# Where the weight sums of a seven-product feed-forward are made, and where they are kept

### Which function is being tuned?

```python
proj = hp @ w_in[l]
dn_o, conv_new, S_new = deltanet_mixer(proj, ...)
sw_o, k_rows, v_rows = swa_prompt(proj, ...)
...
h = layer_norm(DEEP_ALPHA * h + mix @ w_o, ln1_g, ln1_b)
f = jnp.square(jax.nn.relu(h @ w_ff1)) @ w_ff2      # 1024 -> 4096 -> 1024
return layer_norm(DEEP_ALPHA * h + f, ln2_g, ln2_b)
```

### What was edited?

The raw sums are no longer made in block 0. GpSimd makes those of `w_ff1` during the projections, three half sets (128x256 tiles) in each unit; those of `w_ff2` are made in the middle stage, one half set on GpSimd and one on VectorE in each token tile. Each half set is loaded from DRAM, summed in place and stored in a new DRAM buffer `raw_sums`. In the feed-forward every part that is split comes through a ring of four raw buffers, sums from `raw_sums`. The split sums of `w_ff1` are stored in block 0 as before; those of `w_ff2` are split in block 0, split again in block 1 and stored there. Block 2 loads all of them.

```diff
+def weight_sums(engine, done, before, parts):
+
+    a11, a12, a21, a22 = parts
+    engine.tensor_tensor(a22, a21, a22, ALU.add).then_inc(done, 1)
+    engine.tensor_tensor(a21, a11, a21, ALU.subtract).then_inc(done, 1)
+    engine.wait_ge(done, before + 1)
+    engine.tensor_tensor(a11, a22, a11, ALU.subtract).then_inc(done, 1)
+    engine.wait_ge(done, before + 3)
+    engine.tensor_tensor(a12, a12, a11, ALU.subtract).then_inc(done, 1)
...
+def sets_of(u):
+
+    if not u.loop:
+        return [WeightSet(0, k, False) for k in range(2)] if u.n == 1 else []
+    return [WeightSet(u.pair * 3 - 2 + (3 * u.offset + k) // 2, (3 * u.offset + k) % 2, True) for k in range(3)]
...
+        def next_set(n):
+
+            if n.reaches(2):
+                sp.wait_ge((sums.out0, sums.out1)[n.half_set], n.row * 16)
+            sp.dma_start(ahead[:, n.half_set, :, :], weight_set("w_ff", n.row, n.half_set)).then_inc((sums.in0, sums.in1)[n.half_set], 16)
+            if n.reaches(1):
+                store_set(n.before())
+
+        def store_set(n):
+            sp.wait_ge(sums.done, n.row * 8 + n.half_set * 4 + 4)
+            sp.dma_start(weight_set("raw_sums", n.row, n.half_set), ahead[:, n.half_set, :, :]).then_inc((sums.out0, sums.out1)[n.half_set], 16)
...
+            for n in sets[0:1]:
+                next_set(n)
             if conv_unit:
                 store_state(u)
+            for n in sets[1:2]:
+                next_set(n)
             if conv_more:
                 load_conv(u.plus(2))
+            for n in sets[2:3]:
+                next_set(n)
             store_row(u, conv_unit)
...
+        store_set(WeightSet(PAIRS - 1, 1, False))
+        for out in (sums.out0, sums.out1):
+            sp.wait_ge(out, 16 * PAIRS)
         load(Tile(AB_UNIT // 2, 2, False))
...
+        def sum_set(n):
+            pool.wait_ge((sums.in0, sums.in1)[n.half_set], n.row * 16 + 16)
+            weight_sums(pool, sums.done, n.row * 8 + n.half_set * 4, [ahead[:, n.half_set, part, :] for part in range(4)])
...
+        with pool.Fori(1, CONV_UNITS // 2) as i:
+            for k in range(2):
+                low(Tile(i, k + 2, True))
+                for n in sets_of(Tile(i, k, True)):
+                    sum_set(n)
...
+    def is_sum(n):
+        return n % PARTS in SUM_PARTS
+
+    def is_hidden(n):
+        return ORDER[n // PARTS % GROUPS][0] == "hidden"
+
     def split_here(n):
-        return n < PER or n % PARTS in RAW_PARTS
+        return n < PER or not is_sum(n) or n < 2 * PER and not is_hidden(n)
+
+    def stored_here(n):
+        return is_sum(n) and n // PER == (0 if is_hidden(n) else 1)
...
         def load_ring(n):
-            g, s = n // PARTS % GROUPS, n % PARTS
             r, fill = ring(n)
-            before = [i for i in range(PER, n) if i % PARTS in RAW_PARTS and RINGS[i] == RINGS[n] - 4]
-            sp.wait_ge(w_lo_done, SPLITS[before[0]] if before else SPLITS[tile(0, "out", 7, 0, PARTS - 1)])
-            sp.dma_start(raw[r][:, :], io["w_ff"][g, (0, 0, 0, 0, 1, 3)[s]]).then_inc(raw_in[r], 16)
+            if RINGS[n] >= 4:
+                sp.wait_ge(w_lo_done, RINGS[n] - 3)
+            kind, i = wanted(n)
+            if is_sum(n):
+                src = io["raw_sums"][kind, i, {T2: 0, B22: 1, T3: 2, T1: 3}[n % PARTS]]
+            else:
+                src = io["w_ff"][kind, i, {B11: 0, B21: 1, T4: 3}[n % PARTS]]
+            sp.dma_start(raw[r][:, :], src).then_inc(raw_in[r], 16)
...
-            if n + AHEAD >= PER and n + AHEAD < ALL and (n + AHEAD) % PARTS in RAW_PARTS:
+            if n + AHEAD < ALL and split_here(n + AHEAD):
                 load_ring(n + AHEAD)
-            if b == 0:
-                if s in SUM_PARTS:
-                    sp.wait_ge(w_lo_done, SPLITS[n])
-                    store_sums(n)
-                if s == PARTS - 1 and g + 2 < GROUPS:
-                    load_set(g + 2)
-            elif s in SUM_PARTS:
-                if n < PER + PARTS:
-                    for r in range(W_SLOTS):
-                        sp.wait_ge(sum_moved[r], 32 * STORED[r])
+            if stored_here(n):
+                store_sums(n)
+            if not split_here(n):
                 load_sums(n)
...
-            if b == 0:
-                if s == 1:
-                    sums(g, 3)
-                if s in (1, 2, 3) and g + 1 < GROUPS:
-                    sums(g + 1, s - 1)
-            else:
+            if b:
...
+        def load_set(t, half):
+
+            if half or t.reaches(2):
+                sp.wait_ge(sums.out0, sums_in(t, half) - 32)
+            for part, rows in ((0, upper_rows), (2, lower_rows)):
+                sp.dma_start(rows[:, :, :], weight_set("w_ff", t, part, half)).then_inc(sums.in0, 16)
+
+        def store_set(t, half):
+            sp.wait_ge(sums.done, sums_before(t, half) + 4)
+            for part, rows in ((0, upper_rows), (2, lower_rows)):
+                sp.dma_start(weight_set("raw_sums", t, part, half), rows[:, :, :]).then_inc(sums.out0, 16)
...
                 if n:
                     load_lanes(n)
+                    store_set(t, 0)
             load_z(t)
             if m2:
                 load_front(m2)
+            if n and t.reaches(1):
+                load_set(t, 1)
             if t.reaches(2):
                 store_rows(t.plus(-2))
                 store_cols(t.plus(-2))
             if t.reaches(1):
                 load_res(t)
+            if n and t.reaches(1):
+                store_set(t, 1)
...
             if m2:
                 load_attention(m2)
+                load_set(n, 0)
...
             place_pair(t)
+            if chain and n:
+                dve.wait_ge(sums.in0, sums_in(t, 1))
+                weight_sums(dve, sums.done, sums_before(t, 1), sum_parts)
             if chain:
                 residual(p, 1)
...
                 if n:
                     set_lanes(n)
+                    pool.wait_ge(sums.in0, sums_in(t, 0))
+                    weight_sums(pool, sums.done, sums_before(t, 0), sum_parts)
                     small_inverses(n)
```

More of the change, by code:

```diff
@@ L398, in project_stage @@
     gate_in = m.sb("gate_in", [40, 2])
+    ahead = m.sb("ahead", [P, 2, 4, SUM_COLS])
+    sums = Sums(*(Memory(nc, ctx, "ahead").sem(name) for name in ("in0", "in1", "out0", "out1", "done")))
     taps_in = [m.sem(f"taps_in{p}") for p in range(2)]
@@ L577, in low @@
                                ALU.subtract).then_inc(w_lo_done, 1)
+        def sum_set(n):
+            pool.wait_ge((sums.in0, sums.in1)[n.half_set], n.row * 16 + 16)
+            weight_sums(pool, sums.done, n.row * 8 + n.half_set * 4, [ahead[:, n.half_set, part, :] for part in range(4)])
         low(Tile(1, 1, False))
-        with pool.Fori(2, SK_UNIT // 2) as i:
+        for n in sets_of(Tile(0, 1, False)):
+            sum_set(n)
[3 more added lines that the diff above has]
+                for n in sets_of(Tile(i, k, True)):
+                    sum_set(n)
+        with pool.Fori(CONV_UNITS // 2 + 1, SK_UNIT // 2) as i:
             for k in range(2):
@@ L717, in project_stage @@
     return Rest(sync, tensor, gpsimd, scalar, vector, banks, wide, m.sems, (product_done, UNITS * HB), (product_done, (UNITS - 1) * HB),
-                (evacuated, (UNITS - 1) * (HB + 1)), (w_lo_done, UNITS), row_out, 16 * (UNITS - 1), persistent, raw_room, passed)
+                (evacuated, (UNITS - 1) * (HB + 1)), (w_lo_done, UNITS), row_out, 16 * (UNITS - 1), persistent, raw_room, passed,
+                sums, [(sem, 16 * TILES // 2) for sem in x_in + h_out] + [(taps_in[0], 16 * CONV_UNITS)])
 Feed = namedtuple("Feed", "sync tensor gpsimd scalar vector sems")
-Rest = namedtuple("Rest", "sync tensor gpsimd scalar vector banks wide sems product_done odd_done evacuated weights_done row_out row_end room raw_room passed")
+Rest = namedtuple("Rest", "sync tensor gpsimd scalar vector banks wide sems product_done odd_done evacuated weights_done row_out row_end room raw_room passed sums loaded")
 PAIRS, CHUNKS2, GROUPS = 16, 8, 32
@@ L728 @@
 PARTS = 7
-RAW_PARTS, SUM_PARTS = (0, 4, 5), (1, 2, 3, 6)
+SUM_PARTS = (1, 2, 3, 6)
 LN_TILES, TOK = 6, 116
@@ L814, in made_by, with moves, source_of, wanted @@
         return 2 * n + half + 1
+    def is_sum(n):
+        return n % PARTS in SUM_PARTS
+    def is_hidden(n):
+        return ORDER[n // PARTS % GROUPS][0] == "hidden"
     def split_here(n):
-        return n < PER or n % PARTS in RAW_PARTS
+        return n < PER or not is_sum(n) or n < 2 * PER and not is_hidden(n)
+    def stored_here(n):
+        return is_sum(n) and n // PER == (0 if is_hidden(n) else 1)
+    def moves(n):
+        return stored_here(n) or not split_here(n)
+    def source_of(n):
+        return n % PER if is_hidden(n) else PER + n % PER
+    def wanted(n):
+        kind, k, mm = ORDER[n // PARTS % GROUPS]
+        return (0, k) if kind == "hidden" else (1, 2 * k + mm)
     def splits(n):
@@ L823, in mlp_stage @@
     SPLITS = [splits(n) for n in range(ALL)]
```

(37 more changed lines are left out.)

79 lines of the change are left out of this document (41 added, 38 removed).

### What does the profiler show before the change?

One profiled execution on the slowest core, in us unless ns is written; L12 is line 12 of the kernel. 1 busy time (PEld: TensorE's weight loads), 2 busy tenths in 40 slices (PEclk: granted clock), 3 DMA queues, 4 the chain that ended last, 5 costly groups with the idle time before them and its releaser, 6 DMA issues. The chain is left out here.

```text
span 2908.9 us, 51210 instructions
## 1 busy us (share of the span) xinstructions
PE 2615.3 (90%) x18020; PEld 2462.0 (85%) x18020; DVE 1870.7 (64%) x3655; ACT 1124.0 (39%) x2584; POOL 1181.3 (41%) x1695
## 2 busy tenths in 40 slices
PE   5899999987999999986888888878999987999994
PEld 5799999976888888875788888868999977999994
DVE  6643420025666666765888888886766777757765
ACT  4322241124444444443444444433433434334331
POOL 4200003032555555544556565563333245333323
PEclk9899999997999999997999999999999998999997
DMA  5322233233444344423655555556666665666662
GB/s 196 122 98 71 71 87 95 70 125 117 114 114 112 112 112 111 110 72 124 226 193 198 199 192 195 202 176 219 221 216 217 221 199 196 221 218 220 219 199 83
DMA packets 344129, 455.50 MB, mean 157 GB/s; under 512 B 90792, under 2 KB 181096, under 8 KB 341112
## 3 DMA queue, kind: packets, MB, share of 16 engines
q1 hardware_dynamic: 324360, 450.74, 47.8%
q10 hardware_dynamic: 19584, 2.36, 0.5%
HBM read 316.10 MB, written 136.89 MB: 156 GB/s over the span
## 5 line engine op out<-in xcount | busy, mean ns | idle before, releaser
L1097 POOL TENSOR_TENSOR c_w_lo<-c_raw,c_w_hi 128x512 fp32r<-128x512 f32 x416 | 578.1, 1401 | 785.8 <-ACT c_w_hi L1176 784.7
L1176 ACT ACTIVATE c_w_hi<-c_raw 128x512 fp32r<-128x512 f32 x416 | 257.2, 626 | 602.0 <-issue 218.6
L129 PE MATMUL a_inv<-c_x,c_w_hi 128*128 128x348 f32 (+1 forms) x896 | 296.9, 331 | 29.7 <-DVE c_mid_raw L1351 9.9
L131 PE MATMUL a_inv<-c_x,c_w_lo 128*128 128x348 f32 (+1 forms) x896 | 293.3, 327 | 0.0
L130 PE MATMUL a_inv<-c_x,c_w_hi 128*128 128x348 f32 (+1 forms) x896 | 292.8, 327 | 0.0
L1384 DVE TENSOR_TENSOR c_mid<-c_mid_raw,c_mid 128x348 fp32r<-128x348 f32 (+1 forms) x336 | 228.6, 710 | 35.2 <-ACT c_mid L1206 35.2
L2749 POOL TENSOR_TENSOR b_lane_t<-b_lane_a,b_lane_n 128x60 f32<-128x60 f32 (+24 forms) x558 | 164.2, 294 | 190.8 <-DMA b_lane_a<-scratch_at_lanes 148.5
L576 POOL TENSOR_TENSOR a_w_lo<-a_raw,a_w_hi 128x1024 fp32r<-128x1024 f32 x20 | 48.3, 2413 | 389.1 <-ACT a_w_hi L595 389.1
L129 PEld LDWEIGHTS a_inv<-c_x,c_w_hi 128*128 128x128 f32 x896 | 173.3, 193 | 36.2 <-issue 18.9
L129 PE MATMUL a_wide_prod_pair<-c_mid,c_w_hi 128*128 128x348 f32 (+1 forms) x448 | 151.5, 338 | 51.4 <-DVE c_e L1403 13.6
L1351 DVE TENSOR_TENSOR c_mid_raw<-c_mid_raw,a_inv 128x348 f32<-128x348 f32 (+1 forms) x224 | 111.2, 508 | 124.6 <-PE a_inv L131 124.6
(11 more groups left out here) (339 smaller groups left out, 7487.9 us busy)
## 6 DMA issues: line engine op xcount, KB each, us to landing
c_raw<-in_w_ff SPq DMA_DIRECT2D x320, 256.0 KB, 4.0
c_w_hi<-scratch_sums SPq DMA_DIRECT2D x256, 256.0 KB, 3.1
c_w_lo<-scratch_sums SPq DMA_DIRECT2D x256, 256.0 KB, 4.1
scratch_sums<-c_w_hi SPq DMA_DIRECT2D x128, 256.0 KB, 2.0
scratch_sums<-c_w_lo SPq DMA_DIRECT2D x128, 256.0 KB, 2.5
scratch_proj<-a_row SPq DMA_DIRECT2D x22, 1152.0 KB, 5.1
b_qkv<-scratch_proj SPq DMA_DIRECT2D x18, 768.0 KB, 6.3
a_raw<-in_w_in SPq DMA_DIRECT2D x23, 512.0 KB, 5.8
```

Source lines behind the costliest of these rows:

```text
L129: pe.matmul(out, w_hi, x_hi, start=first, stop=False)
L131: return pe.matmul(out, w_lo, x_hi, start=False, stop=last)
L1097: pool.tensor_tensor(w_lo[:, n % W_SLOTS, :], source(n)[:, :], f32(w_hi[:, n % W_SLOTS, :]), ALU.subtract).then_inc(w_lo_done, 1)
L1176: act.activation(w_hi[:, slot, :], source(n)[:, :], ACT.Copy).then_inc(w_hi_done, 1)
```

### How long did it take before?

| | |
|---|---|
| time, median of 3 runs | 2910.19 us (2910.03 to 2911.73) |
| profiled execution | 2910.66 us, span 2908.9 us |
| TensorE matmul busy | 2615.3 us (90%) |
| VectorE busy | 1870.7 us (64%) |
| ScalarE busy | 1124.0 us (39%) |
| GpSimd busy | 1181.3 us (41%) |
| HBM read, written | 316.10 MB, 136.89 MB |

### What did the forecast say?

The prediction took VectorE, not TensorE, to bound block 0 of the feed-forward, and TensorE to be busy throughout in block 1. 2910 - 80 (block 0) + 10 (early stages) + 5 (block 1) = 2845 us, 2815 to 2880 in 8 of 10 cases.

### Did it help?

New time over old: 1.056, so slower.

The kernel after takes 3072.0 us, median of 4 runs (3066.2 to 3088.4), against 2910.7 us before: a ratio of 1.056 (95% interval 1.052 to 1.061). It is 161 us slower where 65 us less was forecast. The profiled execution has a span of 3074.6 us against 2908.9 us.

A forecast was written before the change was run, and what follows sets the result against it.

The forecast's parts named there:

- Most of them hide; I count 10 us lost: Middle stage: most sums hide where GpSimd waits 99.2 us for the lanes' DMA; 10 us lost to later lanes and sync-queue waits.
- Where both have room: Projections: GpSimd and the DMA queues get the sums there and were said to have room for them.
- Block 0's gain: Block 0 of the feed-forward: taking the weight sums out of VectorE's stream gains 80 us, four fifths of the gap.
- VectorE falls under TensorE: Block 0: without the sums VectorE needs 0.128 us a matmul against TensorE's 0.159, though it stays near it.
- The gap itself: Block 0: about 100 us between block 0 as it runs (529 us) and as TensorE alone would run it (428 us).
- Block 1 now splits 64 sums: 5 us lost: Block 1: splitting 64 sums itself and storing 512 KB for each loses 5 us.

### Why was the prediction wrong?

The forecast was 2845 us; the kernel took 3072 us. The main cause is the middle stage, which became 137 us longer (718 to 855 us), because VectorE stood 5.3 us in each of its tiles for the load of its half set and TensorE's clock fell to half behind that wait. With the sums there left out, the stage took 718 us again; with all sums made, but VectorE's half set a tile later, it took 732 us.

- "Most of them hide; I count 10 us lost" to the early stages was the step that failed. They lost 179 us, 42 in the projections and 137 in the middle stage. The argument was from busy shares and from GpSimd's wait for the lanes, and GpSimd's half did hide there. What it left out is that VectorE's half comes through the same buffer: store of the first half (3.1 us), then load of the second (5.3 us), in a stream where the residual and the delta rule stand behind it. With VectorE's half put a tile later, all work and traffic kept, 123 of the 137 us came back, so they were the place of the wait. The work itself cost next to nothing: in that run a tile inside the stage took 36.8 us against 36.7 us before, and a later run with the same middle stage took 719 us for it.

- "Where both have room" failed for the projections by the order of one queue. They became 42 us longer mainly because the store of a unit's row stood in the sync queue behind waits for GpSimd's sums and for the stores of earlier sums, and ScalarE then waited 22 us a unit for the row to be free (before, 8.9 us there, for VectorE). With the row stored first, the projections ended at 649 to 656 us in five runs in place of 665 to 677 us in three, with the sums and their traffic unchanged; loading the next raw weights before the third half set took about 9 us more off (640 to 647 us in four runs). Some 8 us of the loss stay unexplained.

- Block 0's gain was right in kind and too large in size: 80 us were counted, 51 us came. Its pairs of hidden groups went from 28.0 us to 26.7 us, TensorE's own pace, but its pairs of out groups only from 38 us to 31 to 33 us. "VectorE falls under TensorE" (0.128 us a matmul against 0.159) was an average over both kinds, and it fails in the out pairs: before the change VectorE was busy 36.2 of their 38.0 us, and only 5.8 us of that were sums, so 30 us had to stay against TensorE's 26.7; in a hidden pair it was busy 21.6 of 28.0 us, 8.8 of them sums. The gap itself was 80 us (558 us for block 0, 478 us for block 1), not 100: the rates came from windows without the slow first groups that both blocks have.

- "Block 1 now splits 64 sums: 5 us lost" was mis-sized; it lost 37 us. Its out pairs went from 26.7 to 31.3 us. The stores were not the cause: with all stores moved to block 0 and the sums still split twice, block 1 took 515 us; with the sums split once and loaded, 477 us. Spare work on GpSimd and ScalarE at the places of these splits, with no load or store, put the pairs back at 31.3 to 32.6 us; GpSimd's alone gave 28.7 us, ScalarE's alone 26.8 us; with both, GpSimd's also came later, and no run separates the two. Beside GpSimd's work VectorE's low halves of the middle, with both inputs in SBUF, went from 587 to 906 ns, and its evictions, with one input in PSUM, did not slow (507 and 505 ns). The Trainium skill, "SBUF — State Buffer", section "Who interferes with whom", states that a VectorE instruction with two SBUF inputs contends with a GpSimd instruction that reads SBUF, and that one with at most one SBUF input, outside the two-port modes, does not; the trace agrees, also the other way round: GpSimd's 128x256 sums took up to 2.84 us beside the convolution, whose main operations have two SBUF inputs, and 0.74 us otherwise.

The idea itself was good for block 0. With the waits moved, the raw weights loaded earlier and the out sums split once, the same sums made in the same stages give 2873 us, 0.987 of the kernel before (0.985 to 0.989).

### What carries over to other kernels?

An idle share says that work fits on an engine, not that a wait fits into its stream: before work is put into a gap, ask when its data lands, what stands behind it in that engine's order, and what the queue that brings the data must wait for first. Where TensorE is the one that keeps the time, price a wait that reaches it at the wait and the half clock behind it; here about 2 us of idle in a tile cost 8.9 us where the clock fell, and 2 to 3 us where it did not. And work given to GpSimd is paid in part by VectorE, in operations with both inputs in SBUF; doing it once and keeping the result in DRAM was worth 38 us here, though it read 16.8 MB more (374.8 MB against 358.0).

### What did the runs show of the hardware that was not expected?

- Gaps of 1.0 to 3.1 us in TensorE's work were followed by 14 to 17 us at a granted clock of 0.50, with TensorE busy throughout, in fifteen tiles one after the other: the mean over windows of 100 us in the middle stage was 0.81 to 0.86, and 1.00 with the gap gone. Not every such gap did this: with GpSimd's half set earlier, gaps of 1.6 to 2.6 us were followed by 3.4 us at 0.50 or by none. What decides between them no run shows.
- DMA traffic cost little here: with all sums stored in block 0 its windows moved about 270 GB/s, against about 190 GB/s in the kernel after with half of the stores, and it took 505 us against 507 us.
- Two engines' extra work did not add up: in the out pairs of block 1 ScalarE's alone cost 0.0 us, GpSimd's alone 1.9 us, both together, with GpSimd's placed behind ScalarE's, 4.5 to 5.8 us.
